# Reordering the attention heads of a fused Mamba, attention and MLP kernel: scores, weight turns and projections in another order on three engines

**Profile.** The page is one execution under the profiler, slowest core; times in us unless marked ns, Lnnn a source line. Parts: engine busy times, 40 slices in busy tenths (PEclk is TensorE's granted clock), DMA queues, the critical chain, the costliest instruction groups (busy, mean ns, idle before and its releaser), DMA issues.

```text
span 1296.4 us, 17495 instructions
## 1 busy us (share of the span) xinstructions
PE 1242.7 (96%) x6213; PEld 1019.4 (79%) x6213; DVE 845.4 (65%) x1196; ACT 597.7 (46%) x909; POOL 70.8 (5%) x58
## 2 busy tenths in 40 slices
PE   7799999999999999999997999859999999999997
PEld 6688888888888887777776799847888888888885
DVE  4978888888965366777765769996655422455222
ACT  6557556765653256656565542633422211222112
POOL 0011110111010000000000000130000000000000
PEclk9989999999999999999998899879999999999999
DMA  5343333323324322222221222112333333333332
GB/s 158 90 124 84 99 110 97 113 81 102 109 74 130 98 85 79 66 76 70 65 81 33 81 82 82 55 46 64 95 97 95 90 91 97 98 97 94 105 93 81
DMA packets 203290, 115.59 MB, mean 89 GB/s; under 512 B 3456, under 2 KB 201216, under 8 KB 202224
## 3 DMA queue, kind: packets, MB, share of 16 engines
q1 hardware_dynamic: 201472, 104.50, 28.1%
q0 software_dynamic: 1776, 10.53, 2.4%
HBM read 112.85 MB, written 2.16 MB: 89 GB/s over the span
## 4 chain that ended last, share of the span: by engine, by line
PE 88%; DVE 9%; ACT 1%; issue 1%; DMA 1%; SPq 0%; DVEq 0%; ACTq 0%
PE psum L511 75%; PE psum L658 3%; DVE arena L1806 2%; PE psum L694 2%; PE psum L712 1%; PE psum L589 1%; DVE w_lo L1361 1%; PE psum L597 1%; PE psum L580 1%; PE psum L520 1%; DMA w_raw<-a_w_in 1%; PE psum L706 1%; ACT w_hi L934 0%; PE psum L571 0%; PE psum L565 0%
## 5 line engine op out<-in xcount | busy, mean ns | idle before, releaser
L934 ACT ACTIVATE w_hi<-w_raw 128x1024 fp32r<-128x1024 f32 x191 | 202.2, 1059 | 466.0 <-PE psum L511 445.8
L511 PE MATMUL psum<-a_hi,w_hi 128*128 128x512 f32 (+1 forms) x1000 | 360.9, 379 | 5.4 <-DVE w_lo L1361 5.4
L511 PE MATMUL psum<-a_lo,w_hi 128*128 128x512 f32 (+1 forms) x1000 | 354.7, 373 | 0.0
L511 PE MATMUL psum<-a_hi,w_lo 128*128 128x512 f32 (+1 forms) x1000 | 353.1, 371 | 0.0
L1361 DVE TENSOR_TENSOR w_lo<-w_raw,w_hi 128x1024 fp32r<-128x1024 f32 x191 | 234.2, 1226 | 157.0 <-ACT w_hi L934 156.8
L511 PE MATMUL psum<-b_hi,w_hi 128*128 128x512 f32 x576 | 229.7, 399 | 3.8 <-DVE b_lo L1678 2.3
L511 PE MATMUL psum<-b_lo,w_hi 128*128 128x512 f32 x576 | 228.5, 397 | 0.0
L511 PE MATMUL psum<-b_hi,w_lo 128*128 128x512 f32 x576 | 227.3, 395 | 0.0
L511 PEld LDWEIGHTS psum<-a_hi,w_hi 128*128 128x128 f32 x1000 | 183.3, 191 | 48.3 <-issue 12.1
L511 PEld LDWEIGHTS psum<-a_hi,w_lo 128*128 128x128 f32 x1000 | 182.3, 190 | 33.7
L511 PEld LDWEIGHTS psum<-a_lo,w_hi 128*128 128x128 f32 x1000 | 182.3, 190 | 32.0
(11 more groups left out here) (270 smaller groups left out, 1361.7 us busy)
## 6 DMA issues: line engine op xcount, KB each, us to landing
w_raw<-a_w_in SPq DMA_DIRECT2D x49, 512.0 KB, 3.9
w_raw<-w_up SPq DMA_DIRECT2D x32, 512.0 KB, 4.0
w_raw<-w_down SPq DMA_DIRECT2D x32, 512.0 KB, 3.7
arena<-acs POOLq DMA_DIRECT2D x8, 1024.0 KB, 5.1
w_raw<-a_w_out SPq DMA_DIRECT2D x16, 512.0 KB, 3.7
w_raw<-w_kv SPq DMA_DIRECT2D x16, 512.0 KB, 4.0
w_raw<-b_w_in SPq DMA_DIRECT2D x16, 512.0 KB, 3.9
w_raw<-w_in SPq DMA_DIRECT2D x14, 512.0 KB, 3.8
```

Source lines behind the costliest of these rows:

```text
L511: ins = mm(out, wv[:, u.par, k, :], xv[:, k0 + k, c0:c0 + cn], start=(first and begin and i == 0 and n == 0), stop=(last and end and i == ...
L934: ac(w_hi[:, u.par, :, :], w_raw[:, u.par, :, :], ACT.Copy).then_inc(S["hi_ready"], 1)
```

**Timings so far.**

- median of 3 runs: 1296.93 us (1295.27 to 1298.31)
- profiled execution: its time, its span: 1298.31 us, 1296.4 us
- TensorE (PE) busy: 1242.7 us, 96%
- VectorE (DVE) busy: 845.4 us, 65%
- ScalarE (ACT) busy: 597.7 us, 46%
- PE busy, granted clock at 482 to 692 us (heads 1 to 7): 30.00 of each 30 us, 1.00
- PE busy, granted clock at 692 to 702 us (head 8 from 687.6): 8.29 of 10 us, 1.00
- at 702 to 712 us: 5.32 of 10 us, 0.71
- at 712 to 722 us: 7.68 of 10 us, 0.61
- DVE busy, ACT busy at 572 to 602 us: 21.27 and 18.33 of 30 us

**Reference program.**

```python
qg = rms_norm(x, norm_g) @ w_in          # q and gate; k, v come from shared_kv(x)
...
    scores = jnp.einsum("bhiqd,bhikd->bhiqk", qb, k).astype(jnp.float32) * scale
    scores = scores - slopes[None, :, None, None, None] * dist
    probs = jax.nn.softmax(jnp.where(allowed, scores, -jnp.inf), axis=-1)
    weights = probs[:, :, 0] - lam * probs[:, :, 1]
    return jnp.einsum("bhqk,bhke->bqhe", weights.astype(v.dtype), v)
...
out = (rms_norm(out, sub_g) * (1.0 - lambda_init)).reshape(b, s, DIFF_WIDTH)
return x + (out * jax.nn.silu(gate)) @ w_out
```

**Change tried.** Only the order of work within a head changes, on TensorE, ScalarE and VectorE; operations, shapes, buffers and semaphores stay. On TensorE the first projection goes ahead of scores 0 and 1, and the second ahead of scores 2 and 3; the turn of the finished head's output goes behind the third projection and waits for all four score blocks; weights 2 and 3 are turned, and all values computed, behind the whole of the fourth projection, which is no longer cut in two. The two other lists are rearranged to match.

```diff
+                if project:
+                    proj(0)
+                if project and n.reg is None and n.c == 0:
+                    square_sums(KT - 1, ssq)
                 if attend:
                     pe.wait_ge(S["acc_read"], (s * 4 + (M_ATT + 3)).v)
...
                     scores(s, 0)
                     scores(s, 1)
-                proj(0)
+                if not project:
+                    proj(0)
...
+                if not (project and n.reg is None and n.c == 0):
+                    proj(1)
                 if attend:
                     pe.wait_ge(S["scs_ready"], (s * NT + 1).v)
                     scores(s, 2)
                     pe.wait_ge(S["scs_ready"], (s * NT + 2).v)
                     scores(s, 3)
...
-                else:
-                    proj(1)
+                proj(2)
                 if attend and finish:
-                    pe.wait_ge(S["scs_ready"], (s * NT + 3).v)
+                    pe.wait_ge(S["scs_ready"], (s * NT + 4).v)
                     turn_out(f)
-                proj(2)
...
                     turn_v(n)
                 if attend:
                     turn_weights(6, 0, 2, s)
+                proj(3)
+                if attend:
                     turn_weights(4, 2, 3, s)
                     turn_weights(5, 3, 4, s)
-                proj(3, range(4))
-                if attend:
                     pe.wait_ge(S["wt_ready"], (s * 3 + 1).v)
...
                     values(s, 3).then_inc(S["o_ready"], 1)
-                proj(3, range(4, KT))
@@ ScalarE
                 if attend:
+                    prep(u + 2)
                     exps(s, 0)
                     exps(s, 1)
-                    prep(u + 2)
+                prep(u + 3)
+                if attend:
                     exps(s, 2)
                     exps(s, 3)
-                prep(u + 3)
+                    copy_weights(6, 0, 2, s, 1)
+                prep(u + 4)
                 if project:
                     act.wait_ge(S["vt_tp"], (n + 1).v)
...
+                if finish:
+                    out_high(f)
+                prep(u + 5)
                 if attend:
-                    copy_weights(6, 0, 2, s, 1)
                     copy_weights(4, 2, 3, s, 2)
                     copy_weights(5, 3, 4, s, 3)
-                prep(u + 4)
-                if finish:
-                    out_high(f)
+                if project:
+                    act.wait_ge(S["acc_read"], (m + 4).v)
+                    ac(asg[:, n.par, :], agt, ACT.Silu).then_inc(S["sg_ready"], 1)
                 if attend:
                     act.wait_ge(S["o_ready"], (s + 1).v)
...
-                prep(u + 5)
-                if project:
-                    act.wait_ge(S["acc_read"], (m + 4).v)
-                    ac(asg[:, n.par, :], agt, ACT.Silu).then_inc(S["sg_ready"], 1)
@@ VectorE
+                if project:
+                    evacuate(n, 0)
+                    if attend:
+                        lo(u + 2)
+                    else:
+                        b_operand(range(4, KT))
                 if attend:
...
                     biased(s, 0)
                     biased(s, 1)
                 if project:
-                    evacuate(n, 0)
+                    evacuate(n, 1)
+                    lo(u + 3)
                 if attend:
                     biased(s, 2)
-                if project:
-                    if attend:
-                        lo(u + 2)
-                    else:
-                        b_operand(range(4, KT))
-                if attend:
                     biased(s, 3)
                     weigh(s, 0)
                     weigh(s, 1)
-                if project:
-                    evacuate(n, 1)
-                if attend:
-                    weigh(s, 2)
-                if project:
-                    lo(u + 3)
-                if attend:
-                    weigh(s, 3)
                 if finish:
                     gate_out(f)
                 if project:
                     evacuate(n, 2)
                     lo(u + 4)
+                if attend:
+                    weigh(s, 2)
+                    weigh(s, 3)
                 if finish:
                     out_low(f)
+                if project:
+                    evacuate(n, 3)
+                    lo(u + 5)
                 if attend:
                     dve.wait_ge(S["osd_ready"], (s + 1).v)
...
-                if project:
-                    evacuate(n, 3)
-                    lo(u + 5)
```

More of the change, by code:

```diff
@@ L732, in head, with proj @@
                 u, m, s, f = n * 4 + U_ATT, n * 4 + M_ATT, n - 1, n - 2
-                def proj(j, ks=range(KT)):
+                def proj(j):
                     first = n.reg is None and n.c == 0
                     if project:
-                        tile_of(u + j, m + j, *((a_hi, a_lo) if j < 2 else (b_hi, b_lo)), False, ks=ks,
+                        tile_of(u + j, m + j, *((a_hi, a_lo) if j < 2 else (b_hi, b_lo)), False,
                                 ready={0: ("al_ready", 1), 2: ("bl_ready", 1)}.get(j) if first else None)
@@ L749, in head @@
                     scores(s, 1)
-                proj(0)
+                if not project:
+                    proj(0)
+                if project and n.reg is None and n.c == 0:
+                    tile_of(u + 1, m + 1, a_hi, a_lo, False, ks=range(3))
+                    pe.wait_ge(S["nrs_ready"], 1)
+                    spread(bank(6), stat_at(N_RS), TOKENS1, S["nrb_ready"])
+                    tile_of(u + 1, m + 1, a_hi, a_lo, False, ks=range(3, KT))
+                if not (project and n.reg is None and n.c == 0):
+                    proj(1)
                 if attend:
```

**After the run.** Slower: a run takes 1.1% more time than it did.

| | before | changed |
|---|---|---|
| median | 1296.88 us | 1310.81 us (1309.14 to 1311.79) |
| ratio, 95% interval | | 1.0109 (1.0095 to 1.0125): slower, by 1.1% |
| profiled execution: its time, its span | 1298.31, 1296.4 us | 1315.7, 1313.8 us |
| one steady head | 29.45 us | 31.07 us |
| first scores of head 8 to the first small matmul behind it (`sqm`) | 29.93 us | 35.23 us |

What follows compares the result with a forecast made beforehand. TensorE was taken as the bound, with work only moved; seven steady heads at 2.1 us (15 us) plus 4 to 5 us in the drain summed to 19 us, predicting 1316 us, range 1305 to 1324.

Steps and rivals of the forecast that it cites:

- TensorE is the bound: From first attention scores to last projection tile TensorE is always busy; steady heads cannot get shorter than 29.45 us.
- First chain: At the turn of weights 0 and 1: VectorE needs 9.8 us, TensorE has about 8.6; wait about 1.3 us.
- Second chain: After projection 3: ScalarE's split and two copies need 2.9 us, TensorE has about 2.0; another 0.8 us.
- Seven heads make 15 us: Seven steady heads, each 2.1 us longer from the waits for weights and for values: 15 us.
- The drain: Head 8: scores 2 and 3 wait 4.2 us for the second output tile; at low TensorE clock, 4 to 5 us.
- The other side: VectorE and ScalarE run ahead, both waits vanish and the drain's waits shrink: about 1293 us; chance of faster 0.05.

**Why the prediction was right.**

**The main cause.** In the changed kernel VectorE delivers the softmax weights too late for the place at which TensorE turns them. Scores 2 and 3 are computed behind the second projection, so VectorE has bias and maximum of blocks 2 and 3 and the weights of all four blocks to do in the last two tiles of a head, and an evacuation and a `w_lo`, which waits for ScalarE's split, in each of the two. Before the change, weights 1 were ready 5.1 us before TensorE turned them; now they end 1.0 us after TensorE is free for them. TensorE then stands 1.28 us for weights 0 and 1 in each of seven heads, and if that turn is moved back, 1.14 us for weights 3. With 0.36 us for ScalarE's copies of weights 2 and 3, which now stand behind a split, this makes a steady head 1.62 us longer, and the seven heads 11.9 of the 13.9 us. Two cures on VectorE, each on top of earlier copies, show it: with the maximum of each score block taken over the nearest 128 keys alone, as a softmax does not depend on the number subtracted (0.69, 0.95 and 1.22 us down to 0.42), and ScalarE's copies ahead of its split, the head fell from 31.07 to 29.41 us and the kernel took 1299.4 us, where the copies alone had given a head of 30.71 us and 1309.0 us; with the old work and only its order on VectorE (weights 2 and 3 ahead of the evacuation and the `w_lo`), besides the repaired lists of the two other engines (the turn of weights 0 and 1 two steps later, ScalarE's copies ahead of its split, head 8's scores between its output tiles), the head fell to 29.47 us and the kernel took 1298.8 us, where those lists alone had given 30.62 us and 1308.0 us. Before the change the head took 29.45 us.

**TensorE is the bound, so moves can only lose.** Right. Weight loads filled 23.0 to 23.3 us of a head in every kernel, and no order gave a steady head shorter than 29.4 us.

**First chain: VectorE needs 9.8 us from the end of projection 1 to weights 1, TensorE stands there after 8.6 us, so a wait of 1.3 us.** The wait and its place are right. VectorE took from about 585.3 to 594.66 us, 9.4 us, TensorE was free at 593.68, after 8.4 us, and its weight loader waited 1.28 us (1.05 us by the matmul row). That the size fits so well is in part luck: 9.8 less 8.6 is 1.2, both terms were too long, and the error is in the part up to the end of `w_lo` (3.2 us charged, 2.8 measured) while the work behind it took the 6.6 us charged.

**Second chain: 0.8 us per head for ScalarE's split and copies behind the fourth projection.** The mechanism is right, the term is too large. The sum charged 2.9 us for the chain against 2.0 us of turns and values (a difference of 0.9, entered as 0.8). The two copies took 0.95 us together and ended at 602.80, 2.1 us after the turns had begun, not 2.9; the values' weight loads waited 0.28 us, and their train grew from 2.39 to 2.75 us. With only the copies moved ahead of the split the head lost 0.36 us.

**Seven heads make 15 us.** They made 11.9 us in the traces: 2.1 us in the first head (31.11 against 28.99 us) and 1.62 in each of the other six (the seventh by its stretch up to head 8, which in the changed kernel holds one projection of 5.6 us fewer). The missing 3 us are those of the second chain.

**The drain (head 8, the last one): 4 to 5 us, as scores 2 and 3 wait for the second output tile.** Its mechanism is seen: VectorE's bias of scores 2 started 10.4 us after the first scores of head 8, before the change 6.2 us, and VectorE stood idle for 3.56 us ahead of it, waiting for these scores. From the first scores of head 8 to the first square sum of the next block (line 520) behind the output tiles the traces show 72.2 us before and 77.8 us in the changed kernel, 5.5 us more. Of the seven traces with the changed head order, the four with both output tiles ahead of scores 2 and 3 have 77.1 to 78.3 us there, and the three with these scores between the tiles 74.0 to 74.7 us. So in the traces some 3.3 us, by the means, hang on the order of the scores; some 2 us stay with it put back, to which it may belong that VectorE begins late (its bias of scores 0 came 4.3 us after the first scores in the changed kernel, 2.8 us before); this was not tested.

TensorE's clock belongs to this price. It was at its lower level, 1.2 GHz, for longer (us, PE, weight loads, VectorE, ScalarE, GpSimd busy, granted clock, DMA share, GB/s; before, then changed):

```profile
695.00:745.00 50.00, 41.29 (x191) 33.03 (x190) 34.11 (x66) 27.13 (x53) 0.00 (x0) 0.86 0.18 53
```

```profile
695.00:745.00 50.00, 37.40 (x178) 28.63 (x177) 29.17 (x65) 28.16 (x66) 0.00 (x0) 0.80 0.11 32
```

The changed kernel's drain in pieces (us, PE busy, granted clock, DMA share, GB/s):

```profile
712.00:722.00 10.00, 6.27 (x29) 0.51 0.00 0
722.00:732.00 10.00, 3.90 (x14) 0.66 0.00 0
732.00:742.00 10.00, 10.00 (x52) 0.83 0.36 107
```

In the kernel before, the clock was 0.71 and 0.61 in its drain's two slow stretches and full after them. In both kernels it fell during or right after waits of TensorE, which in head 8 came to 6.4 us before and 10.2 us in the changed kernel.

The median does not show this price in full. Of the measured 13.9 us the heads leave only 2.0 us for the drain. The two profiled executions differ by 17.4 us: the heads 11.9, the drain 5.5, and 2.2 us more behind it against 2.1 us less ahead of the attention, where the two kernels have the same work. The profiled execution of the changed kernel also had a lower mean clock (0.977) than the four executions behind its median (0.982 to 0.983). With only the drain's scores put back between the output tiles, the trace showed 3.95 us less from the first scores of head 8 to the small matmul behind it, and the time none (1311.9 against 1310.8 us, intervals overlapping, at mean clocks of 0.977 to 0.980). So the price of the drain in microseconds of the median is not settled; 2.0 us is what is left over, and that it came out below the 4 to 5 us forecast stays unexplained.

**The other side: VectorE and ScalarE run ahead and all waits vanish.** It did not happen: both engines had slack by their sums (21.0 and 17.8 us busy in a head of 31.07), and TensorE waited all the same, because each works through its list in order. In head 8 the waits grew instead of shrinking, as said above.

**The sum.** 19 us were forecast and 13.9 came: the second chain took 0.36 instead of 0.8 us a head (3 us), and for the drain 2.0 instead of 4 to 5 us are left.

**What to carry to other kernels.**

Where one engine is full and the others serve it from ordered lists, slack by busy time can mislead, as it would have here (VectorE 21.0 us busy in a head of 31.07 us): follow the list of the server from the event that releases it to the one that is waited for, and lay it against the work that the full engine has in between. A repair in one list can move the wait to the next item of the same server (here from weights 1 to weights 3, with 0.43 of 1.62 us gained); test the cause by making the server's own piece shorter or by moving it ahead of what nobody waits for yet.

Two repairs whose gains are counted singly (0.43 and 0.36 us a head) need not add: together they gave 0.45.

**What the runs showed of the hardware.**

- VectorE's maximum over 2 x 128, 2 x 256, 2 x 384 and 2 x 512 fp32 numbers per partition took 0.42, 0.69, 0.95 and 1.22 us, so (1.22 - 0.42) / 768 = 1.04 ns a number. The Trainium skill, VectorE: DVE Perf Modes, section The perf-mode tier table, lists this operation at the single rate in every column, and the elementwise operation on two fp32 tensors at the single rate too. The trace agrees: the maximum over 1024 numbers and the difference `w_lo` of 1024 numbers both took 1.22 us. Shortening the maxima by 1.60 us a head, with ScalarE's copies moved ahead of its split, was enough to take a wait of 1.28 us off TensorE.
- The order of the drain went with the granted clock: over 695 to 745 us it was 0.80 in the four traces with both output tiles ahead of scores 2 and 3, and 0.86 in the kernel before and in the three traces with these scores between the tiles.
- Single executions of one kernel differed by up to 6.6 us (1309.1 to 1315.7 us in the changed kernel), which hides effects of 4 us in a single execution. The Trainium skill, TensorE: Matmul & The Clock Gate, Part 1: The HAM clock gate (the "warmup" mystery), says that the number of slow matmuls at a kernel's start varies from run to run of the same kernel. Here the slow stretches of the drain lay elsewhere in each trace; how they differ between executions of one kernel was not traced.
